# Attention scores of two heads in one step, in the upper and the lower 64 rows of the array

**Profile.** How to read it: one execution, slowest core, us unless ns; L and a number is a source line. 1 busy time by engine, 2 the same in 40 slices (tenths; PEclk the granted TensorE clock), 3 DMA queues, 4 the chain that set the end, 5 groups by cost and what they waited for, 6 DMA issues and landing times.

```text
span 2353.8 us, 27990 instructions
## 1 busy us (share of the span) xinstructions
PE 2247.3 (95%) x11165; PEld 1914.4 (81%) x11165; DVE 1288.2 (55%) x1816; ACT 1114.4 (47%) x1780; POOL 150.9 (6%) x128
## 2 busy tenths in 40 slices
PE   7899989989999999999998999999989998988999
PEld 6689978877888888888887888879978877877887
DVE  4454455456545555555556444755456567765545
ACT  5353254545444444444445446544445556664333
POOL 1000002010000000000001000000002000001131
PEclk9999899999999999999999999999999999999999
DMA  6644444554565565666655665645637545643215
GB/s 220 211 116 140 118 126 144 179 188 143 179 196 189 188 189 190 186 188 194 205 192 175 197 196 171 206 136 160 205 112 248 169 138 154 179 134 105 77 50 197
DMA packets 202370, 393.68 MB, mean 167 GB/s; under 512 B 12657, under 2 KB 51833, under 8 KB 200832
## 3 DMA queue, kind: packets, MB, share of 16 engines
q1 hardware_dynamic: 195072, 361.95, 50.3%
q0 software_dynamic: 7168, 29.95, 3.6%
HBM read 383.38 MB, written 8.45 MB: 166 GB/s over the span
## 4 chain that ended last, share of the span: by engine, by line
PE 87%; DVE 6%; ACT 4%; issue 1%; DMA 1%; POOL 1%; SPq 0%; DVEq 0%; ACTq 0%; POOLq 0%
PE gemm L1056 25%; PE gemm L1058 25%; PE gemm L1057 25%; PE bank L1039 4%; PE bank L1126 2%; DVE w_lo L1924 1%; ACT w_hi L1525 1%; PE bank L1415 1%; PE bank L1423 1%; PE bank L1187 1%; DMA w_raw<-in_w_in 1%; PE bank L1428 1%; ACT arena L1824 1%; DVE spare L2354 0%; PE bank L1149 0%
## 5 line engine op out<-in xcount | busy, mean ns | idle before, releaser
L1924 DVE TENSOR_TENSOR w_lo<-w_raw,w_hi 128x1024 fp32r<-128x1024 f32 (+5 forms) x712 | 870.3, 1227 | 742.5 <-ACT w_hi L1525 740.7
L1525 ACT ACTIVATE w_hi<-w_raw 128x1024 fp32r<-128x1024 f32 (+5 forms) x712 | 726.1, 1025 | 664.4 <-PE gemm L1058 622.2
L1056 PE MATMUL gemm<-w_hi,xA_hi 128*128 128x512 f32 (+6 forms) x1952 | 765.7, 392 | 15.0 <-DVE w_lo L1924 15.0
L1058 PE MATMUL gemm<-w_hi,xA_lo 128*128 128x512 f32 (+6 forms) x1952 | 747.5, 383 | 0.0
L1057 PE MATMUL gemm<-w_lo,xA_hi 128*128 128x512 f32 (+6 forms) x1952 | 747.1, 383 | 0.0
L1056 PEld LDWEIGHTS gemm<-w_hi,xA_hi 128*128 128x128 f32 x1952 | 373.8, 192 | 76.4 <-DVE w_lo L1924 17.4
L1058 PEld LDWEIGHTS gemm<-w_hi,xA_lo 128*128 128x128 f32 x1952 | 372.5, 191 | 60.8
L1057 PEld LDWEIGHTS gemm<-w_lo,xA_hi 128*128 128x128 f32 x1952 | 374.0, 192 | 55.7
L1056 PE MATMUL gemm<-w_hi,xB_hi 128*128 128x512 f32 x896 | 356.3, 398 | 0.0
L1058 PE MATMUL gemm<-w_hi,xB_lo 128*128 128x512 f32 x896 | 350.9, 392 | 0.0
L1057 PE MATMUL gemm<-w_lo,xB_hi 128*128 128x512 f32 x896 | 350.1, 391 | 0.0
(11 more groups left out here) (320 smaller groups left out, 1368.8 us busy)
## 6 DMA issues: line engine op xcount, KB each, us to landing
w_raw<-in_w_up SPq DMA_DIRECT2D x128, 512.0 KB, 3.7
w_raw<-in_w_down SPq DMA_DIRECT2D x128, 512.0 KB, 3.7
w_raw<-in_ev_w_in SPq DMA_DIRECT2D x112, 512.0 KB, 3.8
w_raw<-in_w_in SPq DMA_DIRECT2D x64, 512.0 KB, 3.8
w_raw<-in_od_w_in SPq DMA_DIRECT2D x64, 458.0 KB, 3.7
w_raw<-in_w_out SPq DMA_DIRECT2D x32, 512.0 KB, 3.7
w_raw<-in_ev_w_out SPq DMA_DIRECT2D x32, 512.0 KB, 4.1
w_raw<-in_od_w_in SPq DMA_DIRECT2D x32, 512.0 KB, 4.2
```

The source lines that it names most:

```text
L1056: pe.matmul(out, xh, hi, start=(k0 + j == 0), stop=False)
L1058: t = pe.matmul(out, xl, hi, start=False, stop=(k0 + j == nk - 1))
L1525: act.activation(k.w_hi[:, j % SPLIT_SLOTS, 0:GRAN * w], piece, ACT.Copy).then_inc(s["w_hi_made"], 1)
L1924: dve.tensor_tensor(k.w_lo[:, slot, cols], k.raw[:, j % RAW_SLOTS, cols], k.w_hi[:, slot, cols].bitcast(F32), ALU.subtract).then_inc(s["w_ ...
```

**Timings so far.**

| | before |
|---|---|
| median of three runs | 2360.86 us |
| profiled execution, its time | 2355.12 us |
| its span | 2353.8 us |
| mean granted TensorE clock | 0.977 |
| busy: TensorE products, weight loads, VectorE, ScalarE | 95%, 81%, 55%, 47% |
| the chain that ended last, share of TensorE | 87% |
| stretch 400 to 450 us: TensorE, VectorE, ScalarE busy | 49.55, 23.13, 24.71 us |
| same stretch: granted clock, share of DMA | 1.00, 0.57 |
| stretch 100 to 520 us: TensorE's waits before scores (L1126) | 0.7 us, 1 time |

**Reference program.**

```python
HEAD_DIM = 64
HEADS_PER_MIXER = 8
...
    def heads(z):
        n = z.shape[-1] // HEAD_DIM
        return z.reshape(B, T, n, HEAD_DIM).transpose(0, 2, 1, 3)
...
        s_own = jnp.einsum('bhqd,bhkd->bhqk', qb, k_own).astype(jnp.float32) * scale + tab_t[:, t5_bucket(d_own)]
...
        p = masked_softmax(s, mask).astype(v.dtype)
...
    o_a = nsa_attention(qa_g, heads(kca), heads(vca), heads(ksa), heads(vsa), heads(kwa), heads(vwa), ga,
                        cmp_pe, phik_w1, phik_w2, phiv_w1, phiv_w2, rel_bias[:, 0:hm])
    o_b = moba_attention(heads(qb), heads(kb), heads(vb), rel_bias[:, hm:2 * hm])
    log_f = jax.nn.log_sigmoid((fc + fox_bias).astype(jnp.float32)).transpose(0, 2, 1)
    o_c = fox_attention(heads(qc), heads(kc), heads(vc), log_f)
    o_d = dilated_attention(heads(qd), heads(kd), heads(vd), rel_bias[:, 2 * hm:3 * hm])
    o = jnp.concatenate([o_a.astype(h.dtype), o_b.astype(h.dtype), o_c.astype(h.dtype), o_d.astype(h.dtype)], axis=1)
    o = o.transpose(0, 2, 1, 3).reshape(B, T, MIX_WIDTH)
    return o @ w_out
```

**Change tried.** The scores of items n and n + 1 become one step. Its blocks alternate: block 0 of the item in the upper 64 rows, block 0 of the item in the lower 64 rows, then block 1 of each, and so on; each item keeps its own PSUM bank. The pair's scores stand in the slot where the first item had them, so the second item's are two slots earlier than they were; its maximum and exponentials are one slot earlier, and its other stages stay where they were. NSA takes its heads in the order 0, 4, 1, 5, ... so that an item's row half is n % 2, and its small products with compressed keys take the same order. The 128-wide heads keep the steps they had.

```diff
--- before.py
+++ after.py
@@ -181,6 +181,19 @@
             i = (slot - s) // stride
             if 0 <= i < len(items) and stride * i + s == slot and stages[s] is not None:
                 stages[s](items[i])
+        yield
+
+
+def in_pairs(items, both, stages):
+
+    slots = ((1, 2, 3, 4, 5, 6), (2, 3, 5, 6, 7, 8))
+    for slot in range(2 * len(items) + slots[1][-1] - 3):
+        for s in reversed(range(len(stages))):
+            for i, item in enumerate(items):
+                if 4 * (i // 2) + slots[i % 2][s] == slot:
+                    stages[s](item)
+        if slot % 4 == 0 and slot // 2 < len(items):
+            both(items[slot // 2])
         yield
 
 
@@ -413,6 +426,11 @@
         self.at["scores", n] = u = self.use(n % 2)
         self.add("scores", n=n, u=u)
 
+    def pair_scores(self, n):
+        for i in range(2):
+            self.at["scores", n + i] = self.use(i)
+        self.add("pair_scores", n=n, u=(self.at["scores", n], self.at["scores", n + 1]))
+
     def maximum(self, n):
         self.add("maximum", n=n, u=self.at["scores", n])
 
@@ -436,6 +454,10 @@
     def attention(self, items, *then):
         yield from staggered(items, [self.scores, self.maximum, self.exponent, self.turn_p, self.keep_p, self.weigh,
                                      self.result, *then])
+
+    def small_attention(self, items):
+        yield from in_pairs(items, self.pair_scores, [self.maximum, self.exponent, self.turn_p, self.keep_p, self.weigh,
+                                                      self.result])
 
     def mixer_out(self, m):
         for c in (0, 2):
@@ -450,7 +472,7 @@
     def plain(self, m, at, then=()):
         yield from self.pairs(m, "q", 4)
         yield from self.pairs(m, "k", 4)
-        yield from self.attention(range(at, at + HEADS))
+        yield from self.small_attention(range(at, at + HEADS))
         for step in then:
             step()
             yield
@@ -492,7 +514,7 @@
             yield
         yield from self.pairs(0, "q", 4)
         yield from self.pairs(0, "k", 2)
-        yield from self.attention(range(NSA_ITEMS))
+        yield from self.small_attention(range(NSA_ITEMS))
         mixed.append(0)
         yield
         yield
@@ -967,7 +989,7 @@
     def item(self, n):
 
         if n < NSA_ITEMS:
-            return 0, n // HEADS, n % HEADS
+            return 0, n // HEADS, n % HEADS // 2 + 4 * (n % 2)
         return (n - MOBA_AT) // HEADS + 1, 0, n % HEADS
 
     def bias(self, m, h):
@@ -1106,25 +1128,32 @@
         turn(b, [buf[:, tt, at[i + j]:at[i + j] + P] for j in range(2) for tt in range(TT)])
 
     def scores(n, u):
-        m, branch, h = k.item(n)
-        b = n % 2
+        h, b = k.item(n)[2], n % 2
+        a = k.view(EV_A, TT, 4096)
+        q, key = ([a[:, tt, c + h * P:c + (h + 1) * P] for tt in range(TT)] for c in (0, 1024))
+        at, n_at = order.at["rel_turn", HEADS - 1]
         free(b, u)
-        bank = k.bank[b]
-        if m == 4:
-            a = k.view(EV_A, TT, 4096)
-            q, key = ([a[:, tt, c + h * P:c + (h + 1) * P] for tt in range(TT)] for c in (0, 1024))
-            at, n_at = order.at["rel_turn", HEADS - 1]
-        else:
-            qT, kT = k.view(QKT, 4, T), k.view(QKT + 1024, 4, T)
-            half = h // 4 if m == 0 else h % 2
-            r = slice(64 * half, 64 * half + 64)
-            qi, ki = (h % 4, branch) if m == 0 else (h // 2, h // 2)
-            q, key = ([x[r, i, c * P:(c + 1) * P] for c in range(TT)] for x, i in ((qT, qi), (kT, ki)))
-            at, n_at = order.at["pairs", m]
         e.wait_ge(k.bank_read[at], n_at)
         for i, (qb, kb) in enumerate(SCORE_BLOCKS):
-            t = pe.matmul(bank[:, i * P:(i + 1) * P], q[qb], key[kb], start=True, stop=True)
+            t = pe.matmul(k.bank[b][:, i * P:(i + 1) * P], q[qb], key[kb], start=True, stop=True)
         t.then_inc(k.bank_written[b], 1)
+
+    def pair_scores(n, u):
+
+        qT, kT = k.view(QKT, 4, T), k.view(QKT + 1024, 4, T)
+        for b in range(2):
+            free(b, u[b])
+        at, n_at = order.at["pairs", k.item(n)[0]]
+        e.wait_ge(k.bank_read[at], n_at)
+        for i, (qb, kb) in enumerate(SCORE_BLOCKS):
+            for b in range(2):
+                m, branch, h = k.item(n + b)
+                qi, ki = (h % 4, branch) if m == 0 else (h // 2, h // 2)
+                r = slice(64 * b, 64 * b + 64)
+                t = pe.matmul(k.bank[b][:, i * P:(i + 1) * P], qT[r, qi, qb * P:(qb + 1) * P],
+                              kT[r, ki, kb * P:(kb + 1) * P], start=True, stop=True)
+                if i == 2:
+                    t.then_inc(k.bank_written[b], 1)
 
     def turn_p(n, u):
         e.wait_ge(k.bank_read[n % 2], order.at["scores", n] + 1)
@@ -1210,7 +1239,7 @@
         free(0, u[0])
         free(1, u[1])
         for of_keys, tt in ((0, 0), (0, 1), (1, 0), (1, 1)):
-            for h in range(HEADS):
+            for h in (0, 4, 1, 5, 2, 6, 3, 7):
                 g, tok = h // 4, slice(tt * P, (tt + 1) * P)
                 r = slice(64 * g, 64 * g + 64)
                 at = (tt * 4 + h % 4) * N_CMP
@@ -1488,7 +1517,7 @@
 
     stages = {
         "product": product, "first_gain": first_gain, "feed": feed, "vec_turn": vec_turn, "bias_rows": bias_rows,
-        "pairs": pairs, "scores": scores, "turn_p": turn_p, "weigh": weigh, "mixer_out": mixer_out,
+        "pairs": pairs, "scores": scores, "pair_scores": pair_scores, "turn_p": turn_p, "weigh": weigh, "mixer_out": mixer_out,
         "fox_rows": fox_rows, "fox_cols": fox_cols, "cmp_pairs": cmp_pairs, "cmp_hidden": cmp_hidden,
         "cmp_rows": cmp_rows, "cmp_scores": cmp_scores, "cmp_turn": cmp_turn, "cmp_weigh": cmp_weigh, "hidden_turn": hidden_turn,
         "rel_turn": rel_turn, "rel_out": rel_out, "mlstm_turn": mlstm_turn, "mlstm_rows": mlstm_rows,
```

**Estimate beforehand.** The prediction took TensorE to bound the first block's attention. From 2361 us it took 8 for entries and exits and 11 for overlap, and added 4 for waiting: 2346 us, 8 in 10 between 2338 and 2358.

**Effect.** About level: a run takes 0.41% less time than it did.

The kernel with the change takes 2350.97 us (median of five runs, 2348.84 to 2352.0), the kernel before 2360.0 us beside it. The ratio is 0.9959 with a 95% interval of 0.9944 to 0.9973: 9 us less, clear of noise.

What follows compares the result with a forecast made beforehand.

Steps and rivals of the forecast that it cites:

- TensorE bounds the attention of the first block: First block's attention: from 400 to 450 us TensorE is busy 49.55 of 50 us, so time saved there shortens the kernel.
- a single score step costs 1.05 us: One score step on TensorE: 1.51 us between surrounding products less 0.46 for two products alone, so 1.05 us.
- a pair saves one entry and exit of 0.39 us: Score steps: each of 20 pairs enters and leaves once, saving 0.39 us a pair, 8 us in all.
- products in the upper and lower rows run side by side: Paired score steps: products in the two row halves overlap; held the likelier case, without a number for its chance.
- the overlap takes seven instruction times for twelve instructions: Paired score steps: twelve instructions take about seven steps of 0.11 us, saving 0.55 us a pair, 11 us in all.
- waiting costs at most 0.2 us a pair: Bank of each pair's second item: less slack before it is free, up to 0.2 us waiting a pair, 4 us.

**Why the prediction was right.**

The forecast was 2346 us, within 2338 to 2358; the kernel took 2350.97 us against 2360.0. Its steps, one by one:

- That TensorE bounds the attention of the first block, and time taken out of its queue comes off the end: right. In a kernel with the change and with most of the new waits removed (the second head's exponentials one slot earlier), the score steps took 20.3 us less and the waits cost 0.8; its traced span was 19.5 us shorter than that of the kernel before, at the same mean clock of 0.977.
- That a single score step costs 1.05 us: right. Twenty of them vanished, eighteen with 1.05 us each, one with 0.90 and one with 0.34, since the product behind it then had to wait.
- That a pair saves one entry and exit of 0.39 us, 8 us over 20 pairs: right. With both heads of a pair put in the upper rows, where nothing overlaps, a pair step came to 0.66 us more than a single one, so 1.05 - 0.66 = 0.39 us remained saved. The Trainium skill, "TensorEngine Tiling (Array Packing)", Key Properties, says that a change of the tiling mode drains TensorE. The trace agrees in kind: before such a step between two tiles no weights load for 0.35 us.
- That products in the upper and lower rows run side by side: right, and the main cause of the gain. Twelve products take 0.94 us where six took 0.93. With both heads in the upper rows, all else as in the change, the step took 1.60 us and the kernel 2363.13 us, 12.2 us more than the change. Against the kernel before beside it that is a ratio of 1.0015 (1.0004 to 1.0026): without the overlap the change would have been a small loss. The same section of the Trainium skill says that different tiles of the array can load weights and multiply in parallel, and the page gives up to 2x for 64 rows; the trace agrees, with 1.60 against 0.94 us for the whole step, entry and exit included.
- That the overlap takes seven instruction times for twelve instructions, 0.55 us a pair, 11 us: too small. It takes six; 0.66 us a pair, 13 us.
- That waiting costs at most 0.2 us a pair, 4 us: the term that was mis-sized. It was 8.1 us, in six places and not spread over the pairs. The forecast took the time between pairs (7.6 us) and the work in it (about 6) and found room. The second head's exponentials stood one slot before the scores that need their bank. Where both slots fell in one gap between product tiles, whatever held the exponentials up held TensorE up. Three times a group of tiles had just ended, and the copy of its result (1.26 us, not to be begun before the last product) stood ahead of them in ScalarE's list: TensorE stood for 1.83, 1.21 and 1.21 us. Once their maximum had waited for GpSimd's bias (1.20 us), and once ScalarE split a weight tile first (0.44 us). In the sixth place a product with the values waited for VectorE. One slot earlier for those exponentials took the waits before scores from 5.9 us to 0.3 and the loss in the six places from 8.1 us to 0.8. The kernel went from 2350.97 to 2337.19 us; of these 13.8 us about 7.3 are the waits, the rest came with a higher clock (0.977 against 0.973).
- Not in the forecast at all: TensorE's granted clock. Between 195 and 300 us it was 0.82 in the change's trace and 0.87 before, and most of the 5.9 us that neither steps nor waits explain were lost there and up to 400 us (0.93 against 0.97). That the clock took them is read from the two traces; no run isolates it. In the two other kernels with the same waits (blocks not alternating, and both heads in the upper rows) it was 0.89 and 0.84. The kernel before itself ranged from 0.972 to 0.977 over whole executions, and its time with it from 2362.4 to 2354.5 us.

So the sum of the traced executions reads: 20.3 us saved in steps, 8.1 us given back in waits, 5.9 us lost elsewhere, most of it under a lower clock, 6.3 us left. The traced execution of the kernel before had a higher clock (0.977) than most of its executions, so this pair of traces makes the change look smaller than it is. Between the medians it is 9 us. Steps and waits alone give 12.2, which lies within the interval of the measurement (6.4 to 13.2 us). The main cause of the gain is the overlap of the two halves, 13 us of the 20.3; the main reason why 9 and not the forecast 15 us came is the waiting, 8.1 us where 4 were counted. That the total lay only 5 us off is in part luck: an overlap sized 2 us too small stood against waits sized 4 us too small.

**What to carry to other kernels.**

Two products of 64 rows that are issued as neighbours, one in the upper and one in the lower rows, each with its PSUM bank, cost what one costs in this kernel, in f32 and with their weight loads (0.94 against 0.93 us for a step); look for heads that lie in the wrong order for it. When two steps are merged, the earlier of their buffers' releases does not matter but the later does: find what frees the second buffer, and ask what stands before it in that engine's list, above all a copy that cannot begin until the waiting engine has finished something. Average room between steps says nothing of this; the gaps where the release and the step that needs it meet do. And where single traces are compared, look first at the mean clock of each execution: here one kernel's time moved with it by 5 us.

**What the runs showed of the hardware.**

- Three blocks in the upper rows followed by three in the lower still give half of the gain: the step took 1.26 us, between 0.94 (alternating) and 1.60 (upper rows alone). If the lower rows had begun only beside the last upper product, 0.11 us would have been saved, and not 0.34. In that trace a second weight load and a second product with the lengths of a step's first (182 and 373 ns) start 0.33 us after the step did, while the six instructions of the upper rows need 0.66. So work of the second half starts well before the first has issued all of its products.
- A block in f32 is two instructions in the same rows (240 for 20 pairs of six blocks). Even so, alternating by blocks overlaps fully: 0.94 us for twelve against 0.93 for six.
- The stretches at the lower clock differ between traces of nearly equal kernels: 0.82, 0.84, 0.85, 0.87 and 0.89 between 195 and 300 us, with TensorE busy 103.3 of 105 us in each. They differ between executions of one kernel too: the kernel before took 2355.1 us on average at a mean clock of 0.977 and 2359.9 at 0.973 or 0.974. A difference of up to 5 us between two executions cannot be put down to the edit without looking at the clock.
